# First stage of a two-block transformer kernel: inputs laid out as they are needed, constants in the weight queue, four modulation pieces summed by TensorE

### What is the reference?

```python
cond = silu(c)
mod = cond @ w_ada + b_ada                    # 2048 x 12288 weights
sh1, sc1, g1, sh2, sc2, g2 = split(mod, 6)
h = x * (1 + sc1) + sh1
z = h @ w_in + b_in                           # 2048 x 9216 weights
z_u, z_v, z_h, z_g = split(z, ...)
filt = hyena_filters(...)                     # small MLP: sin(sin(feats @ w1) @ w2) @ w3, times a window
k_spec = two_sided_spectrum(filt)             # by products with a DFT matrix
```

### Which lines change?

The host hands the kernel the inputs of the first stage in another layout: each 1 MB piece of `w_ada` (shift and scale columns) and `w_in` (first four chunks) is one array with 8 KB in a row for each partition; `x` comes already turned, in four parts; the small vectors come as columns, in packs; `sgu_w` comes turned. The transposes of `x`, of the vectors and of `sgu_w` on TensorE and their copies out of PSUM are gone. `w3`, the DFT table, the window (in two halves) and `x` are issued by SyncE between the pieces. Of the 32 modulation pieces of the stage four ("p": one each of groups 0 and 3, two of group 2) are summed by TensorE out of `raw`, with `cond` as the moving column, into the same PSUM bank as the group's sum; 28 ("g") stay with VectorE. The order of pieces, filters and groups is another: piece (2, 3) is moved up from "in_vu" into "first" and (1, 3) used before the last modulation, and two of the four later modulation pieces of "in_vu" move to "in_h2". All counts of `fm_full` and `fm_empty` drop by 4, as the four turns of `x` are gone.

```diff
-    ("first", 1, [("aaaaaawaa", "")] + [("aawaawaawaa", "")] * 2 + [("aawaawawaaaw", "www")]),
-    ("in_vu", 1, [("wa", "waaa")]), ("in_h", 2, A2), ("in_h2", 1, A2), ...
+    ("first", 1, [("gggggggpw", ""), ("ggwggwggggw", ""), ("ggwggwggppw", ""), ("ggwggwgwgwgp", "wwww")]),
+    ("in_vu", 1, [("w", "aa")]), ("in_h", 2, A2), ("in_h2", 1, [("wwa", "wwaa")] * 2), ...
-FIRST_W = [(0, 0), (0, 1), (0, 2), (1, 0), (1, 1), (1, 2), (2, 0), (2, 1), (2, 2), (0, 3), (1, 3), (3, 0), (3, 1), (3, 2)]
-LOAD_PARTS = {"first": {"a": 2}, "w_uq": {"w": 4}, "w_ukv": {"w": 4}}
+FIRST_W = [(0, 0), (0, 1), (0, 2), (1, 0), (1, 1), (1, 2), (2, 0), (2, 1), (0, 3), (1, 3), (2, 2), (2, 3), (3, 0), (3, 1), (3, 2)]
+ADDS = (7, 8, 6, 7)
+LOAD_PARTS = {"w_uq": {"w": 4}, "w_ukv": {"w": 4}}
...
+    w_mod = a["w_ada"][0][:, 0:2 * D].reshape(KT // 2, 2, P, 2, 4, CH)
+    w_in = np.stack([a["w_in"][0][:, col:col + CH] for col in IN_COLS[0:4]])
...
+        "k_mod": w_mod.transpose(4, 0, 2, 1, 3, 5).reshape(4, KT // 2, P, UNIT),
+        "k_in": w_in.reshape(4, 4, 4, P, CH).transpose(0, 1, 3, 2, 4).reshape(4, 4, P, UNIT),
+        "k_x": a["x"][0].T.reshape(4, 4, P, S).transpose(0, 2, 1, 3).reshape(4, P, 4 * S),
...
+        sync.dma_start(hid_pack[:], a["k_hidden"]).then_inc(hidden_in, 16)
+        def tables_between(q, u):
+            if (q, u) == (0, 0):
+                sync.dma_start(w3[:], a["k_w3"]).then_inc(w3_in, 16)
+            elif (q, u) == (0, 1):
+                sync.dma_start(dft[:, 0:2]..., a["k_dft"][0]).then_inc(dft_in, 16)
+                load_window(0)
+            elif (q, u) == (0, 2):
+                load_window(1)
+            elif u == 5:
+                load_x(q)
-            if kind == "a":
-                q, k = u // 8, 2 * (u % 8)
-                load(st, 0, j, tuple(w_mod[:, k + e, 0:2, cols(q)] for e in range(2)))
+            if kind != "w":
+                load(st, 0, j, a["k_mod"][u // 8, u % 8])
+                tables_between(u // 8, u % 8)
...
+        def raw_sum(q, u):
+            st, j, bank = ST["first"], group_ada(q, u), sum_bank(q)
+            pe.wait_ge(raw_full[st.slot(j)], st.landed(0, j))
+            for e in range(2):
+                for n in range(8):
+                    col = e * 2 * CH + n * P
+                    ins = mm(ps[:, bank, n:n + 1], raw[st.slot(j)][:, col:col + P], cond[:, 2 * u + e:2 * u + e + 1],
+                             start=u == ADDS[q] and e + n == 0, stop=False, skip_group_check=True)
+            ins.then_inc(raw_summed, 1)
         def group_sum(q):
...
+            for u in range(ADDS[q], 8):
+                raw_sum(q, u)
+            pe.wait_ge(group_added, sum(ADDS[:q + 1]))
...
-        for c in range(3):
-            group_unit(2, c)
-        group_unit(0, 3, True, True)
+        group_unit(2, 0)
+        group_unit(2, 1)
+        group_unit(0, 3, True, False)
+        group_unit(1, 3, False, True)
+        group_unit(2, 2)
         group_sum(3)
         pe.wait_ge(mod_group, 4)
-        group_unit(1, 3, True, False)
+        group_unit(2, 3, True, False)
         for c in range(3):
             group_unit(3, c)
...
-        nc.tensor.transpose(ps[:, 4, 0:KT], c_rows[0:KT, :], ident[0:KT, 0:KT]).then_inc(c_turned, 1)
-        turn_vectors()
-        turn_x(0)
-        turn_x(1)
-        turn_x(2)
-        turn_x(3)
...
# VectorE, stage "in_vu"
-        vu_out(0)
         rest_unit(st, 0, 0)
+        vu_out(0)
         add_ada(st, 0, 1, 2, 0)
         vu_out(1)
-        rest_unit(st, 0, 2)
+        add_ada(st, 0, 2, 2, 1)
         vu_out(2)
-        for n in range(1, 4):
-            add_ada(st, 0, 2 + n, 2, n)
```

More of the change, by code:

```diff
@@ L44 @@
 KB = 1024
+IN_COLS = ([W1, W1 + CH, 0, CH] + [2 * W1 + W1 * part_n + CH * b for b in range(2) for part_n in range(3)] +
+           [5 * W1 + CH * n for n in range(8)])
+COL = dict(pool_scale=0, q_norm=32, kv_norm=36, sgu_b=40, ln1_g=64, ln1_b=80, skip=100)
+CONV = dict(z=0, w=24, b=96)
+PACKED = ("c", "hy_w1", "hy_b1", "hy_w2", "hy_b2", "hy_freq", "hy_w3", "hy_conv_w", "hy_conv_b", "hy_skip", "sgu_w", "sgu_b",
+          "b_m1", "pre_norm_2", "ple_norm_2", "pool_scale_2", "mla_q_norm_2",
+          "mla_kv_norm_2", "positions_2", "k_feats")
 def tables():
@@ L72, in tables, with laid_out, columns, rows_to @@
     }
+def laid_out(a):
+    def columns(name):
+        return a[name].reshape(-1, P).T
+    def rows_to(n, part):
+        return np.concatenate([part, np.zeros((n - part.shape[0], part.shape[1]), np.float32)])
+    twice = [np.concatenate([a[name][0].reshape(-1, HID).T] * 2) for name in ("hy_b1", "hy_b2", "hy_freq")]
+    hidden = [rows_to(P, a["k_feats"]), rows_to(P, a["hy_w1"][0]),
+              rows_to(P, np.concatenate([a["hy_w2"][0]] * 2, axis=1)), *twice, columns("c"),
+              columns("b_ada")[:, 0:2 * KT]]
+    w3 = a["hy_w3"][0]
+    fm_b = np.zeros((P, P), np.float32)
+    for col, part in ((COL["pool_scale"], columns("pool_scale_2")), (COL["q_norm"], columns("mla_q_norm_2")),
+                      (COL["kv_norm"], columns("mla_kv_norm_2")), (COL["sgu_b"], columns("sgu_b")),
+                      (COL["ln1_g"], columns("ln1_g")), (COL["ln1_b"], columns("ln1_b")),
+                      (COL["skip"], columns("hy_skip"))):
+        fm_b[:, col:col + part.shape[1]] = part
+    w_mod = a["w_ada"][0][:, 0:2 * D].reshape(KT // 2, 2, P, 2, 4, CH)
+    w_in = np.stack([a["w_in"][0][:, col:col + CH] for col in IN_COLS[0:4]])
+    return {
+        "k_mod": w_mod.transpose(4, 0, 2, 1, 3, 5).reshape(4, KT // 2, P, UNIT),
+        "k_in": w_in.reshape(4, 4, 4, P, CH).transpose(0, 1, 3, 2, 4).reshape(4, 4, P, UNIT),
+        "k_x": a["x"][0].T.reshape(4, 4, P, S).transpose(0, 2, 1, 3).reshape(4, P, 4 * S),
+        "k_hidden": np.concatenate(hidden, axis=1),
+        "k_w3": np.concatenate([w3[:, 0:2 * W1], w3[:, 2 * W1:4 * W1]]),
+        "k_dft": a["k_dft"].reshape(2, 2, 2, P, S).transpose(0, 3, 1, 2, 4).reshape(2, P, 4 * S),
+        "k_window": a["k_window"].reshape(2, P, 2, CH).transpose(2, 1, 0, 3).reshape(2, P, 2 * CH),
+        "k_sgu": a["sgu_w"][0].transpose(2, 0, 1),
+        "k_fm_ab": np.concatenate([columns("b_m1"), columns("pre_norm_2"), columns("ple_norm_2"), fm_b], axis=1),
+        "k_fm_c": np.concatenate([columns("b_in")[:, 2 * W1 // P:5 * W1 // P], columns("hy_conv_w"),
+                                  columns("hy_conv_b")], axis=1),
+        "k_fm_d": np.concatenate([columns("ln2_g"), columns("ln2_b")], axis=1),
+        "k_freq": np.repeat(a["k_freq"], P, axis=0),
+        "k_pos": columns("positions_2"),
+    }
 A2 = [("wwa", "wwa")] * 2
@@ L81 @@
 STREAM = [
-    ("first", 1, [("aaaaaawaa", "")] + [("aawaawaawaa", "")] * 2 + [("aawaawawaaaw", "www")]),
-    ("in_vu", 1, [("wa", "waaa")]), ("in_h", 2, A2), ("in_h2", 1, A2), ("in_g", 4, [("wwa", "wwaa"), ("ww", "wwa")]),
+    ("first", 1, [("gggggggpw", ""), ("ggwggwggggw", ""), ("ggwggwggppw", ""), ("ggwggwgwgwgp", "wwww")]),
+    ("in_vu", 1, [("w", "aa")]), ("in_h", 2, A2), ("in_h2", 1, [("wwa", "wwaa")] * 2), ("in_g", 4, [("wwa", "wwaa"), ("ww", "wwa")]),
     ("mix", 1, [("ww", "a")] * 8), ("w_o", 1, [("ww", "wawa")] * 4),
@@ L301, in block_kernel @@
     y_fm = [at(f"y_fm{i}", 190 + 4 * i, [4, S]) for i in range(2)]
[L302 to L307, removed]
+    bias_bc = [at(f"bias_bc{i}", kb, [CH]) for i, kb in enumerate((198, 200, 168, 170))]
     ident = at("ident", 202, [P])
-    fm_a = at("fm_a", 202.5, [P])
-    fm_b = at("fm_b", 203, [P])
+    fm_ab = at("fm_ab", 202.5, [2 * P])
+    fm_a, fm_b = fm_ab[:, 0:P], fm_ab[:, P:2 * P]
     fm_c = at("fm_c", 189.5, [120])
@@ L370, in block_kernel @@
     fm_lo = sem("fm_lo")
-    vectors_in = sem("vectors_in")
+    columns_in = sem("columns_in")
     hidden_in = sem("hidden_in")
     w3_in = sem("w3_in")
-    matrices_in = sem("matrices_in")
+    dft_in = sem("dft_in")
+    window_in = [sem(f"window_in{i}") for i in range(2)]
     tables_in = sem("tables_in")
[L376 to L381, removed]
+    x_in = [sem(f"x_in{i}") for i in range(4)]
     ones_set = sem("ones_set")
@@ L402, in block_kernel @@
     part_kept = sem("part_kept")
-    bias_full = [sem(f"bias_full{i}") for i in range(2)]
+    bias_full = [sem(f"bias_full{i}") for i in range(4)]
     gelu_done = sem("gelu_done")
@@ L525, in group_ada @@
     def group_ada(q, u):
-        return nth_load("a", 8 * q + u)
+        if u < ADDS[q]:
+            return nth_load("g", sum(ADDS[:q]) + u)
+        return nth_load("p", 8 * q + u - sum(ADDS[:q + 1]))
     def first_half(q, c, half):
@@ L575, in load @@
                 wait_apart(sync, ada_added, used_a)
+            if st is ST["first"] or st is ST["in_vu"]:
+                used_g, used_p = st.freed("g", i, j), st.freed("p", i, j)
+                if used_g > 0:
+                    sync.wait_ge(group_added, used_g)
+                if used_p > 0:
+                    sync.wait_ge(raw_summed, used_p)
             if isinstance(src, tuple):
@@ L601, in load_bias @@
```

(201 more changed lines are left out.)

223 lines of the change are left out of this document (82 added, 141 removed).

### What did one profiled run look like?

The page is one execution under the profiler, slowest core; times in us unless marked ns, Lnnn a source line. Parts: engine busy times, 40 slices in busy tenths (PEclk is TensorE's granted clock), DMA queues, the critical chain, the costliest instruction groups (busy, mean ns, idle before and its releaser), DMA issues.

```text
span 2662.0 us, 32000 instructions
## 1 busy us (share of the span) xinstructions
PE 2619.7 (98%) x12705; PEld 2192.0 (82%) x12705; DVE 1837.4 (69%) x1917; ACT 1291.8 (49%) x1567; POOL 38.0 (1%) x63
## 2 busy tenths in 40 slices
PE   6989999999999999999999999999999999999999
PEld 3679988888888888888888888888888888988887
DVE  6978788888886644577776867765554665666565
ACT  3345444444344444555555544444444565545463
POOL 0000000000000000000000000000000000000000
PEclk9999999999999999999999999999999999999999
DMA  9988778888878855565555655555565556634554
GB/s 345 373 316 332 269 255 294 302 300 314 296 251 280 283 183 183 195 207 198 192 190 190 200 180 190 190 190 190 195 199 197 182 184 172 184 113 159 198 179 142
DMA packets 295725, 598.49 MB, mean 225 GB/s; under 512 B 21769, under 2 KB 46996, under 8 KB 285348
## 3 DMA queue, kind: packets, MB, share of 16 engines
q1 hardware_dynamic: 285952, 561.56, 62.4%
q0 software_dynamic: 5632, 25.76, 2.9%
q10 hardware_dynamic: 4004, 9.28, 0.9%
HBM read 586.07 MB, written 10.49 MB: 224 GB/s over the span
## 4 chain that ended last, share of the span: by engine, by line
PE 95%; DVE 3%; DMA 1%; ACT 1%; issue 0%; ACTq 0%; SPq 0%; DVEq 0%
PE ps L895 27%; PE ps L897 27%; PE ps L896 27%; PE ps L1018 2%; PE ps L1002 2%; PE ps L1005 2%; PE ps L1004 2%; PE ps L1088 1%; DMA raw<-in_w_ada 1%; DVE w_lo L2259 1%; DVE ada_acc L2287 1%; PE ps L1431 1%; PE ps L1433 1%; PE ps L1432 1%; DVE group_acc L2391 0%
## 5 line engine op out<-in xcount | busy, mean ns | idle before, releaser
L2259 DVE TENSOR_TENSOR w_lo<-raw,w_hi 128x1024 fp32r<-128x1024 f32 x870 | 1051.0, 1221 | 693.3 <-ACT w_hi L1577 691.5
L1577 ACT CAST w_hi<-raw 128x1024 fp32r<-128x1024 f32 x870 | 908.5, 1051 | 1089.1 <-PE ps L897 962.8
L895 PE MATMUL ps<-w_lo,x_hi 128*128 128x512 f32 x2592 | 1022.1, 394 | 7.5 <-DVE x_lo L2406 4.2
L897 PE MATMUL ps<-w_hi,x_lo 128*128 128x512 f32 x2592 | 1012.4, 391 | 0.0
L896 PE MATMUL ps<-w_hi,x_hi 128*128 128x512 f32 x2592 | 1011.8, 390 | 0.0
L895 PEld LDWEIGHTS ps<-w_lo,x_hi 128*128 128x128 f32 x2592 | 489.0, 189 | 112.2 <-DVE x_lo L2406 6.5
L897 PEld LDWEIGHTS ps<-w_hi,x_lo 128*128 128x128 f32 x2592 | 488.5, 188 | 103.0
L896 PEld LDWEIGHTS ps<-w_hi,x_hi 128*128 128x128 f32 x2592 | 489.2, 189 | 101.0 <-issue 1.7
L2287 DVE SCALAR_TENSOR_TENSOR ada_acc<-raw,cond,ada_acc 128x2048 f32<-128x2048 f32 x64 | 150.1, 2345 | 2.1 <-DMA raw<-in_w_ada 1.1
L895 PE MATMUL ps<-w_lo,pooled_hi 128*128 128x512 f32 x384 | 150.2, 391 | 0.0
L897 PE MATMUL ps<-w_hi,pooled_lo 128*128 128x512 f32 x384 | 149.5, 389 | 0.0
(11 more groups left out here) (403 smaller groups left out, 2205.5 us busy)
## 6 DMA issues: line engine op xcount, KB each, us to landing
raw<-in_w_m SPq DMA_DIRECT2D x128, 1024.0 KB, 5.1
raw<-in_w_in SPq DMA_DIRECT2D x72, 1024.0 KB, 6.4
raw<-in_w_ada SPq DMA_DIRECT2D x64, 1024.0 KB, 5.1
raw<-in_pool_w_in SPq DMA_DIRECT2D x64, 1024.0 KB, 5.2
raw<-in_w_ada SPq DMA_DIRECT2D x64, 512.0 KB, 6.8
raw<-in_pool_w_out SPq DMA_DIRECT2D x32, 1024.0 KB, 5.1
raw<-in_ple_w_gate SPq DMA_DIRECT2D x32, 1024.0 KB, 5.1
raw<-in_mla_w_in SPq DMA_DIRECT2D x24, 1024.0 KB, 5.1
```

What stands on the lines that cost most here:

```text
L895: mm(bank, xh, wl, start=start, stop=False)
L897: ins = mm(bank, xl, wh, start=False, stop=stop)
L1577: nc.scalar.copy(by_ktile(st, w_hi[st.half_slot(j, half)][:, 0:n]), raw_half(st, j, half)).then_inc(hi_split, 1)
L2259: tt(by_ktile(st, w_lo[slot][:, 0:n]), raw_half(st, j, half), by_ktile(st, w_hi[slot][:, 0:n].bitcast(F32)), ALU.subtract).then_inc(lo_spl ...
```

### What were the times without the change?

| | before |
|---|---|
| median of 3 runs | 2661.95 us (2661.59 to 2662.98) |
| profiled execution | 2663.37 us, span 2662.0 us |
| TensorE (matmul) busy | 2619.7 us, 98% |
| TensorE weight loads | 2192.0 us, 82% |
| VectorE busy | 1837.4 us, 69% |
| ScalarE busy | 1291.8 us, 49% |
| GpSimd busy | 38.0 us, 1% |
| DMA | 598.49 MB, mean 225 GB/s |
| granted clock, mean | 0.993 |

### What happened to the run time?

Run time stayed within half a per cent, down by 0.21%.

| | before | after |
|---|---|---|
| median | 2663.03 us (20 runs) | 2657.28 us (20 runs, 2651.49 to 2662.1) |
| ratio | | 0.9979, 95% interval 0.9974 to 0.9985 |
| span of the profiled execution | 2662.0 us | 2660.8 us |

The kernel is faster by 5.8 us, where 26 us were predicted, outside the range. The profiled execution after (2662.1 us) is the longest of its 20 runs, 4.8 us above their median, so times read from its trace lie some us later than the median run would show.

A forecast was written before the change was run, and what follows sets the result against it. The first 190 us were taken as bound by transfers: 17 us less up to the fourth modulation, 10 us less behind it, 2 us given back and 1 us gained gave 2661.95 - 26 = 2636 us, range 2627 to 2647 us.

The forecast's parts named there:

- The transfers set the fourth modulation, at 134 us instead of 151 us.: Up to the fourth modulation: 43 pieces and 5 MB of tables take 131 us, plus 3 us; 17 us less.
- 3 us for sums and scaling: At the fourth modulation: time added behind the 131 us of transfers, giving 134 us.
- Transfers get faster with runs of 8 KB.: Loads before the fourth modulation: somewhat faster than 375 GB/s and without the slow start, 131 us instead of 134 us.
- VectorE has air at 117 us of work.: Up to the fourth modulation: VectorE, the near rival, has 117 us of work, so 134 us holds, with little air.
- About 30 us from the fourth modulation to "in_h" instead of 40.4 us.: Behind the fourth modulation: five pieces instead of six (28 us), two of four late adds gone; 10 us less.
- The 7 us read as waiting: Before the change, fourth modulation to "in_h": some 7 us of the 40.4 us is waiting behind VectorE's late adds.
- Everything behind "in_h" is unchanged, the moved adds and the removed transposes nearly cancel.: Later stages stay TensorE-bound; moved adds and ScalarE's table issues may give back 2 us, eight removed transposes give 1 us.

### Why was the prediction wrong?

The prediction had the right direction, 26 us where 5.8 us came. **The main cause: the four modulation pieces summed by TensorE made TensorE the bound of the first stage.** With these pieces back on VectorE and all else as changed the kernel took 2649.9 us instead of 2657.3 us; with their products left out 2643.1 us, which leaves 7 us to the predicted 2636 us. The rest of the change did pay: with the sums back on VectorE and the pieces read in runs of 2 KB again, so that only the turned `x`, the packed constants, the one queue and the new order were left, the kernel took 2654.3 us against 2663.9 us before. Times inside a kernel are those of its profiled execution, which for the changed kernel was 4.8 us longer than the median.

- *The transfers set the fourth modulation, at 134 us instead of 151 us.* This step failed. The modulation was scaled at 160.5 us, before at 150.9 us. That transfers bound the kernel before holds (share 1.01 over its first 150.9 us), but the change lifted that bound and put work on another engine. The prediction put a time on the transfers (134 us) and on VectorE (117 us of work), and gave TensorE no line in the ledger but "3 us for sums and scaling", in which the sums of four pieces should have been. They took 18.9 us: 16 products a piece, of one column each, in two instructions each, between 4.3 and 5 us a piece. TensorE was busy 166.0 of the 170 us from 20 to 190 us, waiting hardly at all, while the DMA share fell from 0.97 to 0.86. VectorE needs two passes of 1.283 us for such a piece.
- *The clock wasn't priced.* While TensorE issued one-column products without a gap, its granted clock fell from 1.00 to 0.50, that is from 2.4 to 1.2 GHz, and stayed there for some microseconds of the dense matmuls behind them: 0.43 us from one to the next instead of 0.23 us. The mean from 20 to 190 us was 0.89, before 0.94; as only the two levels occur, that is an estimate of some 37 us at half clock against some 20 us. The 20 runs of the changed kernel agree: mean clock over the whole kernel 0.990 or 0.991 in the seven of 2660.1 to 2662.1 us, 0.995 in the shortest, 2651.5 us. With the sums replaced by dense products of the length that they have at full clock (3.7 us a piece) the mean was 0.97 and the kernel took 2649.3 us, 8.0 us less than the changed one; the products' time itself explains the 6.2 us down to 2643.1 us. By the ratios to the kernel before, timed beside each, the two parts are 9.3 and 5.1 us. The windows of the changed kernel around the third group's sums (106.84 to 120.1 us):

```profile
106.00:112.00 6.00, 6.00 (x47) 5.88 (x46) 1.11 (x1) 1.99 (x2) 0.00 (x0) 0.89 1.02 386
112.00:118.00 6.00, 6.00 (x29) 6.00 (x30) 1.25 (x2) 0.00 (x0) 0.00 (x0) 0.50 0.53 176
118.00:120.00 2.00, 2.00 (x10) 2.00 (x10) 0.00 (x0) 0.00 (x0) 0.00 (x0) 0.50 0.66 279
```

  Busy is 6.00 of 6.00 and the clock (the column before the DMA share) halves all the same: a full busy column isn't a full clock. The Trainium skill (TensorE: Matmul & The Clock Gate, Part 1) says that a monitor sets the clock gate by how busy TensorE has been, and names two levels, 1.2 and 2.4 GHz. The levels agree with this trace (0.50 and 1.00); by the profile's own busy time, which is full here, the fall wouldn't be foreseen.
- *Transfers get faster with runs of 8 KB.* Right in kind, small in effect. Where nothing held them up they ran mostly at 400 to 427 GB/s in windows of 4 us, before mostly at 367 to 393 GB/s. The Trainium skill (DMA: Bandwidth & Descriptors, section Where 436 GB/s comes from) puts the ceiling of the path at 435 GB/s; the trace comes close to it and once passes it: of the 4 us windows of the changed kernel up to 192 us one, from 180 to 184 us, showed 440 GB/s, the others 427 or less. But the layout was worth 4.8 us (2662.1 us with runs of 2 KB and the sums on TensorE, 2657.3 us with 8 KB) and 4.4 us with the sums on VectorE, as loads also wait for slots. What SyncE waited for in the changed kernel from 18 to 42 us (releaser: us in total, times, longest):

```profile
SPq L619 <- DVE group_acc L2357: 29.8, 6, 9.6
```

  These are VectorE's adds, whose slots come free late; the DMA share was 0.77 between 20 and 40 us.
- *Even without TensorE's sums 134 us was too early.* The prediction had the last modulation piece in at 131 us, that is 50.1 MB at about 380 GB/s from the start without a break, and 3 us for sums and scaling. With TensorE's products left out the piece was issued at 129.6 us, landed 7.7 us later, at 137.3 us, and the modulation was scaled at 143.2 us. So 6.3 us are transfers and 2.9 us what stands behind them: VectorE's last add ended at 138.4 us, and TensorE, which goes in order, was busy with the weight piece ahead until 140.4 us. The transfers had two breaks in that kernel: the DMA share was 0.80 from 20 to 40 us (302 GB/s) and 0.88 from 80 to 100 us, with SyncE waiting mostly for VectorE's adds to free a slot, and 0.99 or more in the other stretches between 20 and 137 us. By the shares that is an estimate of 6.4 us lost. Whether more slots or another order would win it wasn't tried. So of the 26.5 us by which the modulation missed (160.5 less 134), 17.3 us are TensorE's sums and their clock, 9.2 us are this.
- *VectorE has air at 117 us of work.* The work was sized right: VectorE was busy 114.9 us up to the modulation at 143.2 us with TensorE's products left out. The air was less than it looked, as its passes stand in order with waits between them and free the slots of the transfers. With the four pieces back on VectorE it was busy 125.2 us up to the modulation at 149.9 us; the last group sum could start only at 147.8 us, and TensorE waited 9.0 us in all for VectorE's part of the sums, against 0.8 us with the products left out. These waits go with the 6.8 us between 2649.9 and 2643.1 us.
- *About 30 us from the fourth modulation to "in_h" instead of 40.4 us.* Right in size: 31.3 us (160.5 to 191.8 us), and 30.7 and 29.3 us in the kernels with the sums on VectorE and left out. The 7 us read as waiting in the kernel before were in part clock: from 151.15 to 191.55 us TensorE was idle for 4.8 us and busy for 35.7 us, 2.6 us more than 144 matmuls at 0.23 us, as the first ones ran at half clock. Afterwards it was idle for 1.6 us and busy for 29.7 us. This step paid for the modulation that came 9.6 us later, and in the profiled execution paid it almost exactly: "in_h" started at 191.77 us, before at 191.55 us.
- *Everything behind "in_h" is unchanged, the moved adds and the removed transposes nearly cancel.* Right within some 3 us; 1 us was to be lost there, some 2 us were won: from the start of "in_h" to the end of the span 2470.5 us before, 2469.0 us after and 2468.3 to 2468.8 us in the kernels with the sums on VectorE and left out. What the start of "in_h" gains, the kernel gains, one for one.

### What carries over to other kernels?

Before work is moved to an engine, put down a line for every engine in that stage, the receiving one too, with the time from its own rows: in this kernel a piece that VectorE added in 2.6 us (two passes of 1.283 us) took TensorE 4.3 to 5 us in 16 one-column products. Where TensorE is close to the bound, price the clock as well: look at the granted clock and the spacing of the matmuls behind a stretch of one-column products, not at its busy share. When a bound (here the transfers) is widened, the gain ends at the next one, and the trace of the kernel before already shows how near that is: TensorE was busy 154 of the 170 us from 20 to 190 us.

### What did the runs show of the hardware?

- A product of float32 with one moving column is two instructions, 0.107 us apart at full clock and 0.214 us at half clock (16 of them in 1.69 us and in 3.43 us); with 512 columns two of 0.43 us, 3.4 to 3.7 us for eight instructions. Both as full busy time.
- One-column products without a gap went with a fall of the granted clock from 1.00 to 0.50 (9.8 us of them, then 3.4 us, with TensorE busy all the time). Dense products in the same place did not: the clock was 1.00 from 100 to 120 us with two stretches of them of 7.1 us each (0.77 with the one-column products).
- One short group sum alone (1.7 to 1.9 us) also preceded half clock in several places, each with a wait of TensorE behind it: the mean of 0.94 in the kernel before holds such stretches. In another place a group sum of 1.9 us and a wait of 0.9 us left the clock full (from 143.4 us, with TensorE's products left out: 0.23 us from one matmul to the next). How much of such half clock comes from the wait and how much from the sum wasn't separated.
